# Last four row tiles of a fused mixer layer: layer-norm weight and bias moved between VectorE and GpSimd, results kept in PSUM, the last tile in halves, four residual buffers

## The diff under test

- Tiles 12 and 13: ScalarE also makes the negated scaled mean and applies it as a bias while it scales, writing to `rr`; GpSimd then multiplies by the weight and adds the bias. VectorE has nothing more to do for them.
- Tiles 14 and 15: ScalarE writes the scaled tile into the PSUM banks that held its product; VectorE weights it there and adds the bias from there into `rr`.
- Tile 15: TensorE signals each half of the product, and VectorE does the residual sum and the statistics half by half (`last_tile`).
- `weight_last` for tile 14 runs after the statistics of tile 15.
- Four residual buffers, so residual tiles are loaded four ahead.

```diff
...
@@ -1088,7 +1090,7 @@
     lnb = sb("lnb", 198 * KB, [128, D], F32)
     st6 = [sb("st6_%d" % i, 202 * KB + 64 * i, [128, 12], F32) for i in range(4)]
     mv = [sb("mv%d" % i, 202 * KB + 256 + 32 * i, [128, 4], F32) for i in range(4)]
-    lng, xs2 = gate_bc, wst
+    lng, xs2 = gate_bc, wst + [sb("xs2_3", 203 * KB, [128, D], F32)]
 
     def yd(t, step):
 
@@ -1119,20 +1121,20 @@
         join_2(sp)
         sp.dma_start(out=lng[:], in_=lng_d.partition_broadcast(128)).then_inc(s_lnc[0], 16)
         sp.dma_start(out=lnb[:], in_=lnb_d.partition_broadcast(128)).then_inc(s_lnc[1], 16)
-        for t in range(3):
+        for t in range(4):
             sp.dma_start(out=xs2[t][:], in_=x_d[t * 128:(t + 1) * 128, :]).then_inc(s_xs2[t], 16)
         for t in range(16):
-            if t + 3 < 16:
+            if t + 4 < 16:
                 sp.wait_ge(s_yd, yd(t, 1))
-                sp.dma_start(out=xs2[t % 3][:], in_=x_d[(t + 3) * 128:(t + 4) * 128, :]).then_inc(s_xs2[t % 3], 16)
+                sp.dma_start(out=xs2[t % 4][:], in_=x_d[(t + 4) * 128:(t + 5) * 128, :]).then_inc(s_xs2[t % 4], 16)
             if t < 15:
                 if t < 14:
                     sp.wait_ge(s_yp, 2 * t + 2 if t < 12 else 24 + t - 11)
                 else:
-                    sp.wait_ge(s_yz, 4)
+                    sp.wait_ge(s_yz, 2)
                 sp.dma_start(out=out_d[t * 128:(t + 1) * 128, :], in_=rr[t % 4][:]).then_inc(s_out[t % 4], 16)
         for hf in range(2):
-            sp.wait_ge(s_yz, 6 + 2 * hf)
+            sp.wait_ge(s_yz, 4 + 2 * hf)
             sp.dma_start(out=out_d[15 * 128:16 * 128, hf * 512:(hf + 1) * 512],
                          in_=rr[3][:, hf * 512:(hf + 1) * 512]).then_inc(s_out[3], 16)
         for s in range(4):
@@ -1147,7 +1149,9 @@
             pool.wait_ge(s_ya, t + 1)
             pool.tensor_tensor(out=rr[s][:], in0=rr[s][:], in1=lnb[:], op=ALU.add).then_inc(s_yp, 1)
         for t in range(12, 14):
-            pool.wait_ge(s_yz, t - 11)
+            pool.wait_ge(s_yn, t - 11)
+            pool.tensor_tensor(out=rr[t % 4][:], in0=rr[t % 4][:], in1=lng[:], op=ALU.mult).then_inc(s_yw, 1)
+            pool.wait_ge(s_yw, t - 11)
             pool.tensor_tensor(out=rr[t % 4][:], in0=rr[t % 4][:], in1=lnb[:], op=ALU.add).then_inc(s_yp, 1)
 
     def norm_tile(t):
@@ -1173,14 +1177,21 @@
         act.preload_act_table_set("natural_log_exp_and_others")
         for t in range(12, 16):
             s, k = t % 4, t - 12
-            act.wait_ge(s_yd, 72 + 4 * k + 4)
+            act.wait_ge(s_yd, 72 + 4 * k + (4 if t < 15 else 5))
             act.activation(out=mv[s][:, 2:3], in_=mv[s][:, 1:2], func=AF.Ln, bias=consts[:, 1:2]).then_inc(s_yln, 1)
             act.wait_ge(s_yln, k + 1)
             act.activation(out=mv[s][:, 3:4], in_=mv[s][:, 2:3], func=AF.Exp, scale=-0.5).then_inc(s_yrs, 1)
             act.wait_ge(s_yrs, k + 1)
-            act.activation(out=mv[s][:, 2:3], in_=mv[s][:, 0:1], func=AF.Identity, scale=mv[s][:, 3:4]).then_inc(s_yn, 1)
+            act.activation(out=mv[s][:, 2:3], in_=mv[s][:, 0:1], func=AF.Identity, scale=mv[s][:, 3:4]).then_inc(s_ym, 1)
+            if t < 14:
+                act.wait_ge(s_ym, 2 * k + 1)
+                act.activation(out=mv[s][:, 1:2], in_=mv[s][:, 2:3], func=AF.Identity, scale=-1.0).then_inc(s_ym, 1)
+                act.wait_ge(s_ym, 2 * k + 2)
+                act.activation(out=rr[s][:], in_=rr[s][:], func=AF.Identity, bias=mv[s][:, 1:2],
+                               scale=mv[s][:, 3:4]).then_inc(s_yn, 1)
+                continue
             for cols in ((slice(0, D),) if t < 15 else (slice(0, 512), slice(512, D))):
-                act.activation(out=rr[s][:, cols], in_=rr[s][:, cols], func=AF.Identity,
+                act.activation(out=wtile(t)[:, cols], in_=rr[s][:, cols], func=AF.Identity,
                                scale=mv[s][:, 3:4]).then_inc(s_yn, 1)
 
     def tensor_3():
@@ -1233,14 +1244,29 @@
                     for kc in range(8):
                         ins = pe.matmul(wbank(m, hf), lhsT=merged[n % 2][:, kc, (m % 4) * 128:(m % 4 + 1) * 128],
                                         rhs=wo_bf[:, kc, hf * 512:(hf + 1) * 512], start=(kc == 0), stop=(kc == 7))
-                ins.then_inc(s_ymm, 1)
-
-    def weight_last(t):
-
-        s = t % 4
-        dve.wait_ge(s_yn, 2 * (t - 12) + 2)
-        dve.scalar_tensor_tensor(out=rr[s][:], in0=rr[s][:], scalar=mv[s][:, 2:3], in1=lng[:], op0=ALU.subtract,
+                    if hf or m == 15:
+                        ins.then_inc(s_ymm, 1)
+
+    def weight_last():
+
+        dve.wait_ge(s_ym, 5)
+        dve.wait_ge(s_yn, 3)
+        dve.scalar_tensor_tensor(out=wtile(14)[:], in0=wtile(14)[:], scalar=mv[2][:, 2:3], in1=lng[:], op0=ALU.subtract,
                                  op1=ALU.mult).then_inc(s_yz, 1)
+        dve.wait_ge(s_yz, 1)
+        dve.tensor_tensor(out=rr[2][:], in0=wtile(14)[:], in1=lnb[:], op=ALU.add).then_inc(s_yz, 1)
+
+    def last_tile():
+
+        for hf in range(2):
+            cols = slice(hf * 512, (hf + 1) * 512)
+            dve.wait_ge(s_ymm, 16 + hf)
+            dve.scalar_tensor_tensor(out=rr[3][:, cols], in0=xs2[3][:, cols], scalar=ALPHA, in1=wtile(15)[:, cols],
+                                     op0=ALU.mult, op1=ALU.add).then_inc(s_yd, 1)
+            dve.wait_ge(s_yd, yd(15, 1) + 2 * hf)
+            dve.bn_stats(out=st6[3][:, hf * 6:(hf + 1) * 6], in_=rr[3][:, cols]).then_inc(s_yd, 1)
+        dve.wait_ge(s_yd, yd(15, 4))
+        dve.bn_aggr(out=mv[3][:, 0:2], in_=st6[3][:]).then_inc(s_yd, 1)
 
     def vector_3():
         join_2(dve)
@@ -1260,11 +1286,14 @@
                 s = m % 4
                 if m == 0:
                     dve.wait_ge(s_lnc[0], 16)
-                dve.wait_ge(s_ymm, m + 1)
-                dve.wait_ge(s_xs2[m % 3], 16 * (m // 3 + 1))
+                dve.wait_ge(s_xs2[m % 4], 16 * (m // 4 + 1))
                 if m >= 4:
                     dve.wait_ge(s_out[s], 16 * (m // 4))
-                dve.scalar_tensor_tensor(out=rr[s][:], in0=xs2[m % 3][:], scalar=ALPHA, in1=wtile(m)[:],
+                if m == 15:
+                    last_tile()
+                    continue
+                dve.wait_ge(s_ymm, m + 1)
+                dve.scalar_tensor_tensor(out=rr[s][:], in0=xs2[m % 4][:], scalar=ALPHA, in1=wtile(m)[:],
                                          op0=ALU.mult, op1=ALU.add).then_inc(s_yd, 1)
                 dve.wait_ge(s_yd, yd(m, 1))
                 for q in range(2):
@@ -1273,22 +1302,20 @@
                 dve.wait_ge(s_yd, yd(m, 3))
                 dve.bn_aggr(out=mv[s][:, 0:2], in_=st6[s][:]).then_inc(s_yd, 1)
                 if m >= 12:
-                    if m > 12:
-                        weight_last(m - 1)
                     continue
                 dve.wait_ge(s_yd, yd(m, 4))
                 dve.tensor_scalar_add(out=mv[s][:, 2:3], in0=mv[s][:, 1:2], scalar1=LN_EPS).then_inc(s_yd, 1)
                 dve.scalar_tensor_tensor(out=rr[s][:], in0=rr[s][:], scalar=mv[s][:, 0:1], in1=lng[:],
                                          op0=ALU.subtract, op1=ALU.mult).then_inc(s_yd, 1)
-        dve.wait_ge(s_yz, 3)
-        dve.tensor_tensor(out=rr[2][:], in0=rr[2][:], in1=lnb[:], op=ALU.add).then_inc(s_yz, 1)
+        weight_last()
         for hf in range(2):
             cols = slice(hf * 512, (hf + 1) * 512)
-            dve.wait_ge(s_yn, 8 + hf)
-            dve.scalar_tensor_tensor(out=rr[3][:, cols], in0=rr[3][:, cols], scalar=mv[3][:, 2:3], in1=lng[:, cols],
+            dve.wait_ge(s_yn, 4 + hf)
+            dve.wait_ge(s_ym, 6)
+            dve.scalar_tensor_tensor(out=wtile(15)[:, cols], in0=wtile(15)[:, cols], scalar=mv[3][:, 2:3], in1=lng[:, cols],
                                      op0=ALU.subtract, op1=ALU.mult).then_inc(s_yz, 1)
-            dve.wait_ge(s_yz, 5 + 2 * hf)
-            dve.tensor_tensor(out=rr[3][:, cols], in0=rr[3][:, cols], in1=lnb[:, cols], op=ALU.add).then_inc(s_yz, 1)
+            dve.wait_ge(s_yz, 3 + 2 * hf)
+            dve.tensor_tensor(out=rr[3][:, cols], in0=wtile(15)[:, cols], in1=lnb[:, cols], op=ALU.add).then_inc(s_yz, 1)
 
     sync_3(), gpsimd_3(), scalar_3(), tensor_3(), vector_3()
     return nc
```

More of the change, by code:

```diff
@@ L178, in build_program @@
     s_lnc = [sem("landed_ln%d" % i) for i in range(2)]
-    s_xs2 = [sem("landed_xres%d" % i) for i in range(3)]
+    s_xs2 = [sem("landed_xres%d" % i) for i in range(4)]
     s_ymm = sem("y_product")
@@ L187, in build_program @@
     s_yz = sem("last_weighted_by_dve")
+    s_ym = sem("last_means_by_act")
+    s_yw = sem("last_weighted_by_pool")
     s_out = [sem("stored%d" % i) for i in range(4)]
```

## The program it belongs to

```python
def _layer_norm(t, g, b):
    tf = t.astype(jnp.float32)
    mu = jnp.mean(tf, axis=-1, keepdims=True)
    var = jnp.mean(jnp.square(tf - mu), axis=-1, keepdims=True)
    y = (tf - mu) * lax.rsqrt(var + LN_EPS)
    return (y * g.astype(jnp.float32) + b.astype(jnp.float32)).astype(t.dtype)
...
    merged = jax.nn.sigmoid(g_conv) * y_conv + jax.nn.sigmoid(g_mla) * y_mla
    return merged @ w_o
...
    x_new = _layer_norm(DEEPNORM_ALPHA * x + gate_x[:, None, :] * y_x, ln_g, ln_b)
```

## Where the time went without the edit

| | before |
|---|---|
| time, median of 3 (us) | 731.56 (730.59 to 847.48) |
| profiled execution, its own time (us) | 730.86 |
| its span, slowest of 8 cores (us) | 729.8 (cores 726.1 to 729.8) |
| PE busy in the span | 671.4 us (92%) |
| ACT busy | 423.5 us (58%) |
| DVE busy | 327.5 us (45%) |
| POOL busy | 144.1 us (20%) |
| TensorE clock granted, by core | 0.979 to 0.993 |

### Its profile

The page is one execution under the profiler, slowest core; times in us unless marked ns, Lnnn a source line. Parts: engine busy times, 40 slices in busy tenths (PEclk is TensorE's granted clock), DMA queues, the critical chain, the costliest instruction groups (busy, mean ns, idle before and its releaser), DMA issues.

```text
span 729.8 us, 17506 instructions; the slowest of 8 cores (726.1 to 729.8 us)
## 1 busy us (share of the span) xinstructions
PE 671.4 (92%) x6747; PEld 300.9 (41%) x6747; DVE 327.5 (45%) x430; ACT 423.5 (58%) x514; POOL 144.1 (20%) x119
## 2 busy tenths in 40 slices
PE   3558879999999999999998999999999999999993
PEld 0023324444444444444443444444444444444441
DVE  0044552253454232323521656444535655655668
ACT  1037489999999999999998224433121232222233
POOL 1025620100000000001000243317302232232232
PEclk9969999999999999999999999999999999999997
DMA  8999931411310000001100456733501212212224
GB/s 238 329 334 290 263 105 33 144 31 32 132 31 3 26 8 4 2 3 31 31 3 31 155 197 254 242 104 113 177 1 58 87 59 87 80 65 87 68 76 173
DMA packets 21297, 76.39 MB, mean 105 GB/s; under 512 B 2401, under 2 KB 4961, under 8 KB 19042
## 3 DMA queue, kind: packets, MB, share of 16 engines
q1 hardware_dynamic: 21218, 75.28, 32.2%
HBM read 64.52 MB, written 8.39 MB: 100 GB/s over the span
## 4 chain that ended last, share of the span: by engine, by line
PE 58%; ACT 23%; DMA 8%; issue 5%; DVE 3%; SPq 1%; POOL 1%; ACTq 0%; DVEq 0%; POOLq 0%
ACT pt L778 23%; PE pb L1201 15%; PE pb L962 13%; PE pb L1210 8%; PE pb L803 7%; PE pb L1234 6%; PE pb L819 5%; DMA xst<-ctx_t 4%; DMA kT<-krot 2%; PE pb L573 2%; PE pb L840 2%; DMA xst<-x_t 2%; DVE st L1271 1%; DVE rr L1267 1%; SPq L355 1%
## 5 line engine op out<-in xcount | busy, mean ns | idle before, releaser
L778 ACT ACTIVATE pt<-pb 128x1024 bf16<-128x1024 f32 x288 | 280.3, 1021 | 9.8 <-PE pb L803 3.3
L803 PE MATMUL pb<-qT,kT 128*32 128x512 bf16 x2304 | 180.2, 382 | 7.3 <-ACT pt L778 4.7
L1201 PE MATMUL pb<-hxT,wgt 128*128 128x512 bf16 x512 | 115.6, 379 | 0.0
L962 PE MATMUL pb<-hxT,wbf 128*128 128x512 bf16 x448 | 96.9, 379 | 0.0
L819 PE MATMUL pb<-pt,vals 128*32 128x512 bf16 x1152 | 91.3, 381 | 0.0
L803 PEld LDWEIGHTS pb<-qT,kT 128*32 128x32 bf16 x2304 | 51.6, 94 | 93.7 <-issue 90.1
L1168 ACT ACTIVATE sgc<-pb 128x512 f32<-128x512 f32 x32 | 19.1, 598 | 103.5 <-PE pb L1201 97.5
L1201 PEld LDWEIGHTS pb<-hxT,wgt 128*128 128x128 bf16 x512 | 50.1, 98 | 60.4
L962 PEld LDWEIGHTS pb<-hxT,wbf 128*128 128x128 bf16 x448 | 43.8, 98 | 53.0 <-issue 0.4
L281 POOL CAST wbf<-wst 128x1024 bf16<-128x1024 f32 x11 | 11.4, 1040 | 272.5 <-PE pb L840 231.7
L840 PE MATMUL pb<-hxT,wbf 128*32 128x512 bf16 x768 | 59.9, 379 | 0.3
(11 more groups left out here) (117 smaller groups left out, 689.4 us busy)
## 6 DMA issues: line engine op xcount, KB each, us to landing
wst<-w_blk SPq DMA_DIRECT2D x40, 512.0 KB, 4.4
wa<-w_ada SPq DMA_DIRECT2D x8, 1024.0 KB, 17.4
xst<-x_t SPq DMA_DIRECT2D x8, 1024.0 KB, 13.3
wst<-x SPq DMA_DIRECT2D x16, 512.0 KB, 3.8
out<-rr SPq DMA_DIRECT2D x15, 512.0 KB, 2.6
wst<-w_ada SPq DMA_DIRECT2D x8, 512.0 KB, 4.9
wst<-w_o SPq DMA_DIRECT2D x8, 512.0 KB, 4.4
kT<-krot SPq DMA_DIRECT2D x8, 256.0 KB, 8.6
```

The source lines that it names most:

```text
L778: act.activation(out=pt[i % 4][:], in_=Sps[i % 2][:], func=AF.Exp, scale=SM_SCALE).then_inc(s_exp, 1)
L803: ins = pe.matmul(Sps[i % 2][m:m + 32, j * 512:(j + 1) * 512], lhsT=kT[:, h0 + j, kt * 128 + m:kt * 128 + m + 32], rhs=qT[:, qc % 2, h0 + ...
L962: ins = pe.matmul(out, lhsT=wbf[k % 5][:, kc * 128:(kc + 1) * 128], rhs=hxT[:, kc, n * 512:(n + 1) * 512], start=(kc == 0), stop=(kc == 7))
L1201: ins = pe.matmul(gbank(m, t), lhsT=wgt[:, 2 * i + t, kc * 128:(kc + 1) * 128], rhs=hxT[:, kc, n * 512:(n + 1) * 512], start=(kc == 0), st ...
```

## A guess before measuring

VectorE sets the end: two weightings removed, about 1.0 us each, less some 0.5 us for halves, end VectorE near 726.3 and the span at 728.5, 1.3 us less. Off 730.6 to 731.6, that gives 729.8 us, range 728.4 to 731.5.

## Measured

Change in run time: -0.22%.

The changed kernel took 729.73 us (median) against 731.34 us for the kernel before on the same chip: ratio 0.9978, 95% interval [0.997, 0.9987], so 0.95 to 2.2 us less. A few runs of both in which some cores ran at a lower clock are left out of the ratio. The profiled execution took 729.32 us, its slowest core (core 4) had a span of 728.3 us; before it was core 7 with 729.8 us.

The account below looks back on a forecast made before the run.

Parts of the forecast that it names:

- the main term: VectorE's chain in the last 25 us: without weighting tile 12, about 1.0 us net less; tile 13, as much again.
- the last tile in halves: Tile 15 on VectorE: two sums of about 0.75 us replace one of 1.21, plus two 0.1 us waits; some 0.5 us added.
- GpSimd is off the path: GpSimd on tiles 12 and 13: four operations of 2.36 us from about 713.5, done near 723.4, three microseconds before VectorE.
- this way to slower: Last stores queue behind tile 13's if GpSimd slows to about 3.5 us an operation: 732.0 us; slower by over 2%: 0.01.
- The fourth residual buffer: Residual loads: the extra buffer removes no wait that the rows show.
- Working from PSUM: VectorE's final weight and bias, one whole tile and two halves, 5.5 us, at about the same price as before.

## Review

### Why the forecast time was right, and which of its steps were wrong

The forecast was 729.8 us, 1.3 us of gain; the measured 729.73 us lies on it. The direction and the main term were right. Two other steps were wrong and partly cancelled, and that the number fits so closely is luck: in the stretch that the change touches, the traces show a gain of 0.66 us, half of the forecast, while the clock shows 0.95 to 2.2 us on this chip and 0.2 to 1.7 us on a second.

Two words are used below. The chain is the time from VectorE's last `merged` sum, just ahead of the changed part, to VectorE's last record; the tail is the time from there to the end of the span. Both are means of eight cores.

**The main cause: two weightings taken off VectorE.** The forecast said that VectorE's chain sets the end and that moving the weight of tiles 12 and 13 to GpSimd takes 1.0 us off for each. Shown, on the slowest cores: between the sums of tiles 13 and 14 the distance fell from 4.03 to 2.95 us, between tiles 14 and 15 from 4.01 to 2.95, so 1.08 and 1.06 us. With only these two multiplications put back on VectorE, the chain grew from 24.8 to 26.8 us and the time was that of the kernel before (ratio 1.0, [0.9991, 1.0009]). So all the rest of the change together gives no gain that can be measured.

**Term mis-sized: the last tile in halves.** The forecast charged 0.5 us: 0.3 for two sums of 0.75 us in place of one of 1.21, 0.2 for two more waits. The sums took 0.69 and 0.67 us, and all in all the halves took 0.33 us more of VectorE (from tile 15's first sum to the weighting of tile 14: 722.18 - 719.35 = 2.83 us before, 718.82 - 715.66 = 3.16 after), but without them VectorE waits 0.33 us for the second half of the product, a wait that the forecast put at nothing: with the last tile whole the chain was 24.84 us against 24.80. The net is nothing. Not foreseen was 0.13 us at tile 11: its sum starts 2.60 us after the last merge instead of 2.73. In the kernel before, three waits stand in VectorE's queue between the end of that product (703.45) and the sum (703.69); the diff moves two of them, for the residual and for the earlier store, ahead of the wait for the product. That this makes the 0.13 us is a reading that wasn't tried by itself. Together 1.08 + 1.06 - 0.33 + 0.13 = 1.94 us; the chain fell by 26.73 - 24.81 = 1.92, not by the 1.4 forecast (the forecast's terms add up to 1.5; it had VectorE end 1.4 us earlier and the span 1.3).

**Step that failed: "GpSimd is off the path".** The forecast had GpSimd done three microseconds before VectorE and the last store landing 2.1 us after VectorE's end, as before. GpSimd's durations were right (2.35 us each, done at 721.95 on the slowest core, 2.4 us before VectorE's 724.36). But what GpSimd releases isn't a result, it is half a megabyte to be stored. In program order tile 14's store stands behind tile 13's, so 1.57 MB (two tiles and two halves) were issued from 722.02 to 724.9. At 400 GB/s, the middle of the 375 to 418 that the trace shows from 723 to 726, that alone takes some 3.9 us; with the 244 GB/s of the next microsecond the last bytes moved after 727, when VectorE had been done for more than 2.6 us. The span ended at 728.3, 3.94 us after VectorE, where it was 2.12 on the slowest core before. Over eight cores the tail grew from 2.17 to 3.43 us, so 1.26 of the 1.92 us were given back. With GpSimd's multiplication left out (tiles 12 and 13 without the weight) tile 13's store left four microseconds earlier, the chain stayed at 24.80 us, the tail fell to 2.31 us and the time was 0.9971 of before [0.9961, 0.9981]. So the delay is made by the late release. A run with three residual buffers shows the same from the other side: on one core VectorE waited 1.2 us for its last residual and ended 1.17 us later, and the span, read from the last merge, was 28.27 us, as in the changed kernel (28.23). With tile 13's store on ScalarE's queue, so that it didn't hold back tile 14's, the tail was 2.83 us: 0.60 of the 1.26 us lost, about half, go with the place of that store in SyncE's queue. Most of the other half, the 0.52 us between 2.83 and 2.31, is put down to the volume, by difference.

The forecast had named this way to slower, with the stores of tiles 13 and 14 leaving together, but asked for a GpSimd slowed to 3.5 us an operation before the last stores would queue. No slowing was needed: the condition should have been worked out from bytes and rate, not from whether GpSimd's end passes VectorE's.

**The other parts.** The fourth residual buffer was forecast to remove no wait. With three buffers and all else of the change the time was that of the changed kernel (ratio to before 0.9983 [0.9974, 0.9993]), but waits did appear: VectorE waited 1.2 us on one core, and on the others its chain grew by 0.26 us or less. They cost nothing because the stores set the end. Working from PSUM cost what was forecast: the whole tile's weighting 1.29 us, its bias 1.23 us, against 1.26 and 1.23 in SBUF.

**Spans of the slowest cores mislead here.** They fell by 1.5 us (729.8 to 728.3), which looks like the whole gain. But of that 1.4 us lie ahead of the changed part: the last merge began at 700.96 on the slowest core before and at 699.56 on the slowest after, while over the cores of one execution it varies by more than three microseconds. Read from the last merge on, chain and tail together fell from 28.89 to 28.23 us in the mean of eight cores: by 0.66 us.

**What stays open.** 0.66 us (0.73 in the second chip's execution, against the same trace of before) is less than the timed 0.95 to 2.2 us of the first chip and lies inside the 0.2 to 1.7 us of the second (0.9987 [0.9977, 0.9997]). The traces name no further place for a gain. On the second chip the mean span of all cores over the timed executions fell by 0.96 us, with a standard error of 0.15, so 0.73 us there agrees with the clock within the noise. Leaving GpSimd's multiplication out shortened the mean span by 1.92 us, and chain and tail by 1.78. No gain ahead of the last stage is needed to explain these; whether there was one of some tenths of a microsecond on the first chip, the runs don't decide.

### What to carry to other kernels

At the end of a kernel, an engine that is done before the critical one can still cost time, when what it releases is a store: add up the bytes that are released in the last few microseconds, divide by the rate that the trace shows, and compare with the time that is left. Where one can, take the tiles of the slow engine from further ahead, so that their stores have gone when the last ones start, and let no late store stand in the queue in front of an early one; here an early release was shown to help by leaving work out, and a version that keeps the work and releases early wasn't run. For a change in the last stage, read all cores from a common point just ahead of it; the slowest core's span carries the start of the stage with it.

### What the runs showed of the hardware

**On two neighbouring cores the store rate fell by a third and more in the fourth microsecond, and the longest tails came on neighbours.** In the changed kernel cores 4 and 5 had the longest tails, 3.94 and 3.95 us, and on the second chip cores 0 and 1, 3.71 and 3.75 us. Each core's times count from its own first record. By these times cores 4 and 5 reached the last merge 0.3 us apart, cores 0 and 1 of the second chip 0.04 us apart, and in each pair with a lag of over two microseconds the later core had the shorter tail (3.03, 3.14, 3.04, and 2.99 on the second chip). The record doesn't show that the spans of two cores begin at the same moment, so that these lags are real is assumed. Core 5 and core 7 of the changed kernel, by microsecond:

```profile
723.00:724.00 1.00, 0.00 (x0) 0.00 (x0) 0.90 (x2) 0.00 (x0) 0.00 (x0) 0.50 1.00 401
724.00:725.00 1.00, 0.00 (x0) 0.00 (x0) 0.06 (x1) 0.00 (x0) 0.00 (x0) 0.50 1.05 414
725.00:726.00 1.00, 0.00 (x0) 0.00 (x0) 0.00 (x0) 0.00 (x0) 0.00 (x0) 0.50 0.99 367
726.00:727.00 1.00, 0.00 (x0) 0.00 (x0) 0.00 (x0) 0.00 (x0) 0.00 (x0) 0.50 0.77 195
```

```profile
724.00:725.00 1.00, 0.00 (x0) 0.00 (x0) 0.76 (x2) 0.00 (x0) 0.00 (x0) 0.50 1.07 426
725.00:726.00 1.00, 0.00 (x0) 0.00 (x0) 0.00 (x0) 0.00 (x0) 0.00 (x0) 0.50 0.97 379
726.00:727.00 1.00, 0.00 (x0) 0.00 (x0) 0.00 (x0) 0.00 (x0) 0.00 (x0) 0.50 0.99 381
```

Cores 4 and 5 move 418 and 401 GB/s from 723 to 724 and 244 and 195 from 726 to 727, with the DMA engines still 1.07 and 0.77 busy; core 7 holds 381. A limit that the pair shares would fit this. It isn't shown: it rests on these patterns and on the assumed common start, and no run moved one core's stores away from its neighbour's.

The Trainium skill, HBM Reference, section Specifications (TRN2), states that the two cores of an HBM domain share its bandwidth, and that with both streaming each gets about 358 GB/s. Core 4's mean lies near that: (418 + 401 + 375 + 244) / 4 = 360 GB/s from 723 to 727. Microsecond by microsecond it doesn't: for the first three, cores 4 and 5 moved 367 to 418 GB/s. No run here shows whether the two were storing at the same moment.
